# One attention run over all eight MLA heads for the context tokens of a hybrid diffusion backbone

## The diff under test

For context tokens each head gets its own key, value and query buffer, and the outputs of the four head pairs get four buffers. All keys, values and queries are built first, one head after another; then one `run_attn` works through the 16 jobs of all heads; then the output projection of mixer B is issued as eight tasks of four matmuls each. The lowest 32 rows of each key and query buffer are cleared with a memset per head. The path of the latent tokens is as before.

```diff
--- before.py
+++ after.py
@@ -964,13 +964,34 @@
             WQ0, WQ1, WK, WV = 0, 1024, 2048, 2560
             nt6 = nt + (1 if sample else 0)
 
+            if not sample:
+                fo_ = o
+                PB = []
+                for h_ in range(8):
+                    PB.append(dict(k=arena[:, fo_:fo_ + 512], v=arena[:, fo_ + 512:fo_ + 1024].rearrange("p (t c) -> p t c", c=128),
+                                   q=arena[:, fo_ + 1024:fo_ + 1536], K=Res(f"pk{h_}"), V=Res(f"pv{h_}"), Q=Res(f"pq{h_}")))
+                    fo_ += 1536
+                obc4 = [arena[:, fo_ + i * 512:fo_ + (i + 1) * 512] for i in range(4)]
+                OBC4 = [Res(f"obc4_{i}") for i in range(4)]
+                fo_ += 2048
+                assert fo_ <= ARENA, fo_
+
+            def hbufs(h):
+                if sample:
+                    return dict(k=khb, v=vhb, q=qhbs[h % 2], K=KH, V=VH, Q=QHs[h % 2])
+                return PB[h]
+
             def kv_tasks(h):
+                hb = hbufs(h)
+                khb, vhb, KH, VH = hb["k"], hb["v"], hb["K"], hb["V"]
                 bi = h % 2
                 vcol = 0 if bi == 0 else 64
                 ocol = 64 if bi == 0 else 0
                 tasks = []
 
                 def t_init():
+                    if not sample:
+                        op("dve", lambda e: e.memset(khb[96:128, :], 0.0), writes=(KH,))
                     op("dve", lambda e: e.memset(vhb[:, :, ocol:ocol + 64], 1.0), writes=(VH,))
                     op("dve", lambda e: e.tensor_copy(out=khb[64:96, :], in_=krv[:, :]), reads=tuple(KR), writes=(KH,))
                 tasks.append(t_init)
@@ -1004,7 +1025,8 @@
                 return tasks
 
             def q_tasks(h):
-                qhb, QH = qhbs[h % 2], QHs[h % 2]
+                hb = hbufs(h)
+                qhb, QH = hb["q"], hb["Q"]
                 tasks = []
                 for lt, t in enumerate(tiles):
                     def t_q(lt=lt, t=t):
@@ -1063,7 +1085,31 @@
             side_o += [("A", f_) for f_ in oproj_tasks([0, 1, 2, 3], [(lambda tok, c=c: qa[:, c, tok]) for c in range(4)],
                                                        lambda lt: [QAH[c][hh][lt] for c in range(4) for hh in range(2)])]
             trk.barrier()
-            for h in range(8):
+            if not sample:
+                jobs = []
+                for h in range(8):
+                    hb = hbufs(h)
+                    op("dve", lambda e, hb=hb: e.memset(hb["q"][96:128, :], 0.0), writes=(hb["Q"],))
+                    flush(kv_tasks(h))
+                    flush(q_tasks(h))
+                for h in range(8):
+                    hb = hbufs(h)
+                    bi = h % 2
+                    base = 64 * bi
+                    cB = h // 2
+                    for s_i in range(2):
+                        q0 = s_i * 256
+                        groups = []
+                        for kb in range(2):
+                            k0 = s_i * 256 + kb * 128
+                            groups.append(dict(k=hb["k"][:, k0:k0 + 128], q=hb["q"][:, q0:q0 + 256], K=hb["K"], Q=hb["Q"],
+                                               v=hb["v"][:, k0 // 128, :], V=hb["V"], c0=0, n=256, mask=None))
+                        jobs.append(dict(groups=groups, finish=(lambda ob, base=base, cB=cB, q0=q0: normalize(
+                            ob, base, 256, None, obc4[cB][base:base + 64, q0:q0 + 256], (OBC4[cB],)))))
+                run_attn(jobs, mscale, pop_side)
+                side_o += [("B", f_) for f_ in oproj_tasks([4, 5, 6, 7], [(lambda tok, c=c: obc4[c][:, tok]) for c in range(4)],
+                                                       lambda lt: list(OBC4))]
+            for h in (range(8) if sample else []):
                 bi = h % 2
                 base = 64 * bi
                 cB = h // 2
```

## The program it belongs to

```python
def attn_mixer_context(h, w_in, sink, q_norm, kv_norm, w_qb, w_kvb, w_out):
    qa, ka, va, q_mla, ckv, kr = _attn_project(h, w_in, q_norm, kv_norm, w_qb)
    oa = dense_attention(qa..., ka, va, HEAD_DIM ** -0.5, sink...)      # mixer A
    k_m, v_m = _mla_keys(ckv, kr, w_kvb)                                # per head: 64 nope + 32 rope, v 64
    ob = dense_attention(q_mla[:, :, :, None, :], k_m, v_m, MLA_SCALE)  # mixer B
    out = concat([oa, ob]) @ w_out

def dense_attention(q, k, v, scale, sink=None):
    s = einsum('bqhgd,bkhd->bhgqk', q, k) * scale
    p = _softmax_with_sink(s, sink)
    return einsum('bhgqk,bkhd->bqhgd', p, v)
```

## Baseline

| what | value |
|---|---|
| time, median of 3 runs | 6439.25 us (6407.21 to 6592.78) |
| profiled execution | 6408.11 us, span 6407.1 us |
| spans of the eight cores | 6369.3 to 6407.1 us |
| PE busy | 4778.5 us (75%) |
| DVE busy | 2973.2 us (46%) |
| ACT busy | 2425.4 us (38%) |
| mixer B of the context tokens, layer 0 | from 244.5 us to 333.4 us |

### Profiler output for the unedited kernel

One profiled execution on the slowest core, in us unless ns is written; L12 is line 12 of the kernel. 1 busy time (PEld: TensorE's weight loads), 2 busy tenths in 40 slices (PEclk: granted clock), 3 DMA queues, 4 the chain that ended last, 5 costly groups with the idle time before them and its releaser, 6 DMA issues.

```text
span 6407.1 us, 73358 instructions; the slowest of 8 cores (6369.3 to 6407.1 us)
## 1 busy us (share of the span) xinstructions
PE 4778.5 (75%) x22302; PEld 2008.7 (31%) x22302; DVE 2973.2 (46%) x4351; ACT 2425.4 (38%) x4104; POOL 79.5 (1%) x154
## 2 busy tenths in 40 slices
PE   1456677868887886888854667787888877768887
PEld 0123222224333432334321332222333334323332
DVE  1332344455554444555524415553555535445555
ACT  1335677741113423411133395676211151242112
POOL 0000000000000000000000000000000000000000
PEclk9678988889999997999975998897999988879998
DMA  8111000012221001133221100001222100001111
GB/s 174 32 36 30 1 1 1 7 29 48 51 46 29 7 1 27 27 53 53 40 45 29 37 1 1 1 1 20 43 43 49 38 15 7 14 14 27 27 27 66
DMA packets 35548, 191.88 MB, mean 30 GB/s; under 512 B 3936, under 2 KB 6304, under 8 KB 14944
## 3 DMA queue, kind: packets, MB, share of 16 engines
q0 software_dynamic: 21600, 157.30, 13.9%
q1 hardware_dynamic: 13568, 29.89, 1.5%
HBM read 332.27 MB, written 12.19 MB: 54 GB/s over the span
## 4 chain that ended last, share of the span: by engine, by line
PE 64%; ACT 13%; DVE 9%; issue 6%; DMA 6%; another core or an unknown queue 1%; ACTq 0%; DVEq 0%; SPq 0%; POOLq 0%
PE bank L514 16%; PE bank L532 16%; PE bank L606 6%; PE bank L579 5%; PE bank L1231 4%; DMA ring<-wstream 4%; PE bank L716 4%; PE bank L1048 3%; ACT pt L592 3%; PE bank L1318 3%; PE bank L1152 2%; ACT arena L484 2%; DVE arena L522 2%; ACT ft L519 1%
## 5 line engine op out<-in xcount | busy, mean ns | idle before, releaser
L491 DVE SCALAR_TENSOR_TENSOR x<-bank,der,x 128x512 f32<-128x512 f32 x1760 | 1299.7, 750 | 526.2 <-PE bank L532 214.4
L532 PE MATMUL bank<-arena,ring 128*128 128x512 bf16 x5120 | 1168.1, 387 | 299.4 <-DVE arena L522 273.8
L514 PE MATMUL bank<-arena,ring 128*128 128x512 bf16 x5120 | 1144.5, 382 | 75.5 <-ACT arena L484 66.8
L519 ACT ACTIVATE ft<-bank 128x512 f32<-128x512 f32 x640 | 382.2, 597 | 2093.8 <-PE bank L514 2000.2
L592 ACT ACTIVATE pt<-bank,negc 128x512 bf16<-128x512 f32 (+3 forms) x1760 | 965.0, 644 | 373.2 <-PE bank L579 256.4
L579 PE MATMUL bank<-arena 128*128 128x512 bf16 (+3 forms) x1760 | 654.4, 376 | 212.7 <-ACT arena L1061 94.2
L532 PEld LDWEIGHTS bank<-arena,ring 128*128 128x128 bf16 x5120 | 499.9, 99 | 964.5 <-issue 418.4
L522 DVE TENSOR_TENSOR arena<-ft 128x512 bf16<-128x512 f32 x640 | 443.1, 692 | 766.2 <-ACT ft L519 763.9
L606 PE MATMUL bank<-pt,arena 128*128 128x512 bf16 (+3 forms) x1760 | 640.8, 367 | 194.8 <-ACT pt L592 191.1
L514 PEld LDWEIGHTS bank<-arena,ring 128*128 128x128 bf16 x5120 | 501.3, 98 | 690.7 <-issue 103.3
L626 DVE TENSOR_TENSOR arena<-bank,ft 64x512 bf16<-64x512 f32 (+1 forms) x192 | 115.1, 599 | 776.1 <-ACT ft L625 766.5
(11 more groups left out here) (148 smaller groups left out, 3095.9 us busy)
## 6 DMA issues: line engine op xcount, KB each, us to landing
ring<-wstream POOLq DMA_DIRECT2D x150, 1024.0 KB, 10.5
x<-xT SPq DMA_DIRECT2D x8, 1280.0 KB, 45.4
yT<-ft SPq DMA_DIRECT2D x40, 256.0 KB, 2.1
rope_t<-ropeA SPq DMA_DIRECT2D x8, 512.0 KB, 4.1
ropeB_all<-ropeB SPq DMA_DIRECT2D x8, 128.0 KB, 2.9
ockvT<-ft SPq DMA_DIRECT2D x2, 256.0 KB, 6.7
okT<-ft SPq DMA_DIRECT2D x2, 256.0 KB, 12.4
ov<-ft SPq DMA_DIRECT2D x2, 256.0 KB, 18.6
```

Source lines behind the costliest of these rows:

```text
L491: op("dve", lambda e: e.scalar_tensor_tensor(out=xs, in0=banks[b][:, :], scalar=dv(l, half * 3 + 2, j, grp), in1=xs, op0=ALU.mult, op1=ALU ...
L514: ins = e.matmul(banks[b][:, :], lhsT=w1[:, kc * 512 + c * 128:kc * 512 + c * 128 + 128], rhs=hbuf[:, kc, t * TS:(t + 1) * TS], start=(kc ...
L519: op("act", lambda e, b=b, ti=ti: e.activation(out=tmp[ti][:, :], in_=banks[b][:, :], func=AF.Relu), reads=(BANK[b],), writes=(TMP[ti],))
L532: ins = e.matmul(banks[b][:, :], lhsT=w2[:, c * 1024 + j * 128:c * 1024 + j * 128 + 128], rhs=h1[hi][:, c, :], start=(c == 0), stop=(c == 3))
```

## On the chip

The kernel needs nearly the same time, 0.39% less.

The changed kernel takes 6389.04 us (median of 27 runs) against 6410.77 us of the kernel before (median of 28) in the same comparison. The ratio is 0.9961 with a 95% interval of 0.9953 to 0.9970: faster by 25 us (19 to 30), where about 20 us more than before had been forecast.

What follows compares the result with a forecast made beforehand. No engine was taken as full in the loop of heads; phases in a row, 34 + 50 + 15 = 99 us against 89, add 10 us per layer, 20 in all, to 6407 to 6439 us: about 6445 us, range 6400 to 6485.

Steps and rivals of the forecast that it cites:

- Where the work binds: Loop of heads in context mixer B: no engine full, VectorE busy 49.0 of 72.1 us, TensorE 41.2, ScalarE 25.7.
- the clearest price: Loop of heads in context mixer B: the score matmul waits 17.6 us for the key cast; the change removes those waits.
- The build of all heads: Context mixer B: building keys, values and queries takes 4.2 us a head with the memsets, 34 us for eight.
- The run of 16 jobs: Context mixer B's attention: about 50 us, from 38.4 us for the same form, with first eight steps 2.2 us instead of 1.2.
- The exposed output projection: Behind mixer B's attention: 32 matmuls at 0.43 us plus the last add, 15 us; before, only 8 matmuls stood exposed.
- What is saved on VectorE is spent because phases that had overlapped now stand in a row: Context mixer B: 24 fewer adds save 18 us of VectorE, yet each layer takes 10 us more, 20 in all.
- The strongest way to the other side: Full clock in dense matmuls, builds under attention's start, 17.6 us of key waits lost per layer, tail halved: about 6390 us.
- The time of before: Whole kernel before the change: taken as 6407 to 6439 us, to which the forecast added 20 us.
- the change stays within 2%: Whole kernel: time within 2% of before, chance 0.95; faster by over 2% 0.02, slower by over 2% 0.03.

## Review

### Why the prediction was wrong

The forecast: each of the two stages of context mixer B takes 99 us instead of 89, 34 for building all heads, 50 for the run of all jobs and 15 for an exposed output projection, and the kernel 6445 us, 20 more than before. The main cause of the measured outcome: lined up one behind the other, these parts took only 35.0, 35.8 and 10.7 us, so that the stages became shorter, from 89.1 and 90.4 us to 81.5 and 81.6 us, 16.5 us together. In the loop of heads before, every head's build, scores, normalise and residual adds had waited for one another. Either half of the change ends enough of that: with all heads in one run and all 40 adds kept the stages took 82.6 and 82.5 us, with the loop of heads kept and only the output projection of all heads summed in PSUM first (16 adds) 81.0 and 82.5 us.

- **Where the work binds: right, but its price was not.** No engine was full in the loop of heads. The score matmul's wait for the key cast, named as the clearest price, fell from 17.6 us to 0.6 as forecast. But with the loop kept and the adds cut it stayed at 18.3 us, and the stage became as short.
- **The build of all heads: right.** Forecast 34 us, measured 35.0 us (243.63 to 278.64), nearly all of it VectorE's work. With the two added memsets per head taken out, the stage fell by another 9.2 us, to 72.3 us: the added work stood fully exposed.
- **The run of 16 jobs: the term that failed.** The forecast put about 50 us behind the build: 38.4 us, the time of mixer A's run of the same form, and a microsecond more for each of the first eight steps (a step is one key block), which also carry mixer A's output projection. These two terms add up to 46.4 us; 50 comes out with the three further steps by which the value matmuls trail the scores, 8 x 2.2 + 27 x 1.2 us. The run ended 35.8 us behind the build, 14 us earlier, for three reasons. First, the eight steps took 12.1 us instead of 17.6, as six of them ran at full clock. Second, the 27 steps behind them took 28.0 us (286.5 to 314.5) instead of 32.4. Their pitch was borrowed from mixer A's run, 2.4 us a job; but mixer A writes its outputs over its own queries, and eight of its 32 score matmuls had to wait for a normalise (14.9 us in all). With outputs in buffers of their own, mixer A's run shrank from 38.2 to 32.8 us. Mixer B's run, which writes elsewhere, takes 2.0 us a job, (314.04 - 287.91) / 13, at the pace of ScalarE's chain. Third, the first scores were issued 4.2 us before the build ended, an overlap that the sum put at nothing.
- **The exposed output projection: right in place, too long.** Forecast 15 us, measured 10.7 us. Here and in the eight steps the forecast reckoned with TensorE at half clock; the loop of heads before was granted 0.62. In the packed matmuls the clock rose, as TensorE's timeline of the kernel after (core 1) shows:

```profile
274.55 1.91 PE L1070 MATMUL bank<-arena,ring 128*128 128x512 bf16 x4
...
277.23 1.91 PE L1070 MATMUL bank<-arena,ring 128*128 128x512 bf16 x4
...
279.57 1.02 PE L1070 MATMUL bank<-arena,ring 128*128 128x512 bf16 x4 [0.30 <-DVE x L491]
...
280.65 1.03 PE L1070 MATMUL bank<-arena,ring 128*128 128x512 bf16 x4
...
314.61 9.71 PE L1070 MATMUL bank<-arena,ring 128*128 128x512 bf16 x32 [1.84 <-DVE arena L626]
```

  Four matmuls take 1.91 us at half clock and 1.02 us at full clock, and the 32 at the end 9.71 us, at a granted 0.74, where 32 x 0.43 = 13.8 us had been put down. The Trainium skill, "TensorE: Matmul & The Clock Gate", section "Wait — 56ns, not 53.3ns?", gives 426.7 ns from start to start of such matmuls at the lower level and 215.7 ns at the higher; the trace agrees (0.43 us before; 0.86 / 4 = 0.215 us from 279.57 us to the start of the next score matmul at 280.43 us).
- **"What is saved on VectorE is spent because phases that had overlapped now stand in a row": wrong in the balance.** The two halves of the change don't add up. In the loop of heads the 24 adds, with the matmuls in front of them, were worth 12 us between the first normalise and the last (70.8 and 71.5 us with them, 58.7 and 59.7 without) against some 4 us of longer tail. In the run of all heads they were worth 5 us (36.5 against 31.5 us), again against 4 us of tail. Batching brings 9 to 10 us per layer beyond the smaller number of adds (72.3 us without the memsets against 81.0 and 82.5 us in the loop), which the two memsets per head give back.
- **The strongest way to the other side** was named with its time, 6390 us, and was the likelier side; but that its time fits this well is partly luck. It asked for full clock in the dense matmuls (granted 0.81 and 0.74), for builds under the run's start (4.2 of 35 us came), for a layer shorter by 17.6 us (it was 7.6 and 8.8 us) and for half the tail (10.7 us of the 15).
- **The time of before.** That the change stays within 2%, given 0.95, held. 6445 less the 20 us forecast puts it at 6425 us; in the comparison it was 6410.77 us. So about 14 of the 56 us between forecast and measurement come from there, and some 36 from the two stages.
- **Open:** the comparison with the kernel before gives 25 us (19 to 30), and the mean span of the eight cores 24 us (21 to 27), the stages in the traces 16.5 us. What the remaining 7 us or so are is not shown: in single profiles the rest of the kernel, span less stages, is 6208 us before and 6209 and 6204 us after the change, within what it varies by.

### What to carry to other kernels

Before a stretch is used as the price of another "of the same form", look at what ended the waits in it: a run that writes in place can be slower by waits that the new one doesn't have. When no engine is full, count what stands in the chain from one round to the next: here 24 adds of 0.75 us, with the matmuls in front of them, lengthened the loop of heads by 12 us and the run paced by ScalarE's chain by 5. A wait's total does not say what its removal brings: with only the adds and their matmuls taken out of the loop the stage got 8 us shorter, and 18 us of waits for the key cast were still in it. And when phases are lined up instead of overlapped, each of them gets its own limit, so every clear or copy left in the phase of its limiting engine counts in full (here 9.2 us per stage for 16 small memsets).

### What the runs showed of the hardware

A memset of 32x512 bf16 took longer on VectorE (0.485 us) than a copy of a 32x512 bf16 tile from SBUF to SBUF (0.284 us); by four of its sizes here (128x256 in 0.272 us, 32x512 in 0.485, 128x1024 in 0.91, 32x2304 in 1.98) it goes by the elements of a row and not by the rows. The Trainium skill, "VectorE: DVE Perf Modes", section "Zero memsets can be issued as uint32 (trn2)", states a fixed time per element whatever the type, with which the proportion between these sizes agrees, and that a clear to zero of 2-byte elements can be issued over 4-byte ones at half the count; no run here tried that. A score matmul over 96 rows took as long as one over 128 (0.417 us at half clock). In the kernel after, the granted clock fell back to half at 292.7 us; in the 6.2 us before that TensorE had been busy 2.4 us, between waits for ScalarE.
